# The expert biases of a routed decoder layer: from one 128-row product behind each weight chunk to four 32-row products ahead of the chunks

## The edit

Four bias products in one place, two row groups, ahead of the chunks.

- `sel` has 64 rows instead of 128, with ones in row e and in row 32+e. To make it, a small tile `ident2` [64, 33] is computed once on VectorE, early in the kernel.
- `bup` has 64 partitions of 1024 columns: the gate half of `b_up` in partitions 0 to 31, the linear half in 32 to 63. Two loads bring them; the zeroing of the rest and its wait are gone.
- The bias products now stand ahead of a pair of chunks, in the new function `up_bias`, and open the accumulation (`start=True`). They have 32 array rows each: those with rows 0 to 31 write the gate's bank, those with rows 32 to 63 the bank of the linear half. In the narrow form there are four for a pair of chunks (two row groups, two column groups), in the wide form two.
- The wait for `glu_out` moves from between chunks 2 and 3 to ahead of chunk 2.

```
-        sel = sb("sel", [P, SLOTS])
+        sel = sb("sel", [2 * NE, SLOTS])
+        ident2 = sb("ident2", [2 * NE, NE + 1])
-        bup = hT[:, :, :].rearrange("p k n -> p (k n)")[:, 0:2 * D]
+        bup = hT[:, :, :].rearrange("p k n -> p (k n)")[0:2 * NE, 0:D]
...
             pool.wait_ge(h2_turned, 2 * NJ)
-            pool.memset(bup, 0.0).then_inc(bup_clear, 1)
-            pool.wait_ge(bup_clear, 1)
-            pool.dma_start(bup[0:NE, :], b_up[0]).then_inc(ld_bup, 16)
+            for half in range(2):
+                pool.dma_start(bup[half * NE:(half + 1) * NE, :], b_up[0, :, half * D:(half + 1) * D])\
+                    .then_inc(ld_bup, 16)
...
+            link(V.tensor_tensor(ident2[:, :], ident[0:2 * NE, 0:NE + 1], ident[0:2 * NE, NE:2 * NE + 1], ALU.add))
...
             def sel_for(e):
-                V.tensor_scalar(sel[:, :], ones[:, :], ident[:, bass.ds(e, 1)], None, ALU.mult)\
+                V.tensor_scalar(sel[:, :], ones[0:2 * NE, :], ident2[:, bass.ds(e, 1)], None, ALU.mult)\
                     .then_inc(sel_ready, 1)
...
+            def up_bias(h, width):
+                tiles = SLOTS // width
+                cols = COLS // tiles
+                for a in range(tiles):
+                    at = h * COLS + a * cols
+                    for part in range(2):
+                        rows_of = slice(part * NE, (part + 1) * NE)
+                        pe.matmul(ps[a * width:(a + 1) * width, UP_BANKS[2 * h + part], 0:cols],
+                                  sel[rows_of, 0:width], bup[rows_of, at:at + cols], start=True, stop=False)
...
-                                        start=(k == 0), stop=(k == KT - 1 and bias_at is None))
-                if bias_at is not None:
-                    for a in range(tiles):
-                        at = bias_at + a * cols
-                        ins = pe.matmul(ps[a * width:(a + 1) * width, UP_BANKS[j], 0:cols],
-                                        sel[:, 0:width], bup[:, at:at + cols], start=False, stop=True)
+                                        start=(k == 0 and not biased), stop=(k == KT - 1))
...
             def up(n, turn, u, h, width):
+                if h == 1:
+                    pe.wait_ge(glu_out, 2 * n + 1)
+                up_bias(h, width)
                 for j in (2 * h, 2 * h + 1):
                     expert_chunk_landed(turn, u, j)
-                    if j == 3:
-                        pe.wait_ge(glu_out, 2 * n + 1)
-                    products(u, j, width, turned_tokens(hgT, width), (0, D, COLS, D + COLS)[j])
+                    products(u, j, width, turned_tokens(hgT, width), True)
```

More of the change, by code:

```diff
@@ L203, in build @@
         ld_bup = sem("ld_bup")
-        bup_clear = sem("bup_clear")
         sel_ready = sem("sel_ready")
@@ L1128, in tile_of, with products @@
                 return m // blocks, m % blocks
-            def products(u, j, width, tokens, bias_at=None):
+            def up_bias(h, width):
[7 more added lines that the diff above has]
+                                  sel[rows_of, 0:width], bup[rows_of, at:at + cols], start=True, stop=False)
+            def products(u, j, width, tokens, biased=False):
                 slot = EXPERT_RING[(u * EXPERT_CHUNKS + j) % NRING]
@@ L1234, in expert_pass @@
                 sized(last, lambda width: combine(p * GAT + NE, p * GAT + NE + 1, width))
-            pe.wait_ge(ld_bup, 16)
+            pe.wait_ge(ld_bup, 32)
             pe.wait_ge(turn_clear, 1)
```

## The program it belongs to

```
def expert_block(args):
    xk, e = args
    a = xk @ w_up[e] + b_up[e]                        # 1024 -> 2048
    a_glu = jnp.minimum(a[:, :D_EXPERT], SWIGLU_LIMIT)
    a_lin = jnp.clip(a[:, D_EXPERT:], -SWIGLU_LIMIT, SWIGLU_LIMIT)
    o = a_glu * jax.nn.sigmoid(SWIGLU_ALPHA * a_glu) * (a_lin + 1)
    return o @ w_down[e] + b_down[e]                  # 1024 -> 1024
```

## The kernel as it stood

| what | value |
|---|---|
| executions | 1618.4, 1611.12, 1618.02 us |
| median | 1618.02 us |
| profiled execution, from the first to the last instruction | 1613.8 us |
| what lies around that span in the profiled execution | not given |
| mean granted clock of TensorE (1 is 2.4 GHz) | 0.955 |
| TensorE busy | 1422.7 us, 88% |
| experts in the trace | 27 narrow, 5 wide |

### Its profile

How to read it: one execution, slowest core, us unless ns; L and a number is a source line. 1 busy time by engine, 2 the same in 40 slices (tenths; PEclk the granted TensorE clock), 3 DMA queues, 4 the chain that set the end, 5 groups by cost and what they waited for, 6 DMA issues and landing times.

```text
span 1613.8 us, 24505 instructions
## 1 busy us (share of the span) xinstructions
PE 1422.7 (88%) x9490; PEld 874.0 (54%) x9491; DVE 515.6 (32%) x1339; ACT 272.7 (17%) x454; POOL 24.2 (2%) x43
## 2 busy tenths in 40 slices
PE   5799897799997999899979997999799999979995
PEld 4577676344554544445545554555455455545553
DVE  2279523221232321222222332332222222323333
ACT  1111201110111111111211111122121112111113
POOL 1030000000000000000000000000000000000000
PEclk9799997799998999999999998999899999989998
DMA  8934757055797986758997998999799689989930
GB/s 293 354 114 150 275 210 261 7 209 212 280 357 279 358 291 239 284 209 313 361 370 285 377 378 291 354 378 370 284 359 353 229 309 359 379 313 333 376 128 31
DMA packets 225563, 456.35 MB, mean 283 GB/s; under 512 B 4992, under 2 KB 5624, under 8 KB 225365
## 3 DMA queue, kind: packets, MB, share of 16 engines
q1 hardware_dynamic: 225050, 452.74, 77.7%
q0 software_dynamic: 160, 1.00, 0.2%
q10 hardware_dynamic: 203, 0.22, 0.0%
HBM read 452.54 MB, written 2.01 MB: 282 GB/s over the span
## 4 chain that ended last, share of the span: by engine, by line
PE 71%; issue 6%; ACT 5%; DVE 2%; DVEq 0%; ACTq 0%
PE ps L1138 50%; PE ps L1112 7%; PE ps L1192 7%; PE ps L1144 4%; ACT ufull L546 2%; ACT sq L528 1%; ACT sq L550 1%; PE ps L1223 1%; DVE uv L869 1%; PE ps L1093 0%; PE ps L1062 0%; PE ps L948 0%; PE ps L1252 0%; PE ps L1070 0%; DVE hT L897 0%
## 5 line engine op out<-in xcount | busy, mean ns | idle before, releaser
L1138 PE MATMUL ps<-ring,sq 128*64 128x256 f32 (+1 forms) x2848 | 398.4, 397 | 25.9 <-ACT sq L550 25.9
L1138 PEld LDWEIGHTS ps<-ring,sq 128*64 128x64 f32 (+1 forms) x2848 | 230.0, 141 | 175.1 <-issue 88.4
L843 DVE TENSOR_SCALAR sg<-ps 128x512 f32<-128x512 f32 x64 | 44.3, 692 | 611.2 <-PE ps L1144 611.2
L1138 PE MATMUL ps<-ring,ufull 128*64 128x256 f32 (+1 forms) x1408 | 198.5, 400 | 14.4 <-ACT ufull L546 14.4
L1138 PEld LDWEIGHTS ps<-ring,ufull 128*64 128x64 f32 (+1 forms) x1408 | 117.2, 142 | 89.1 <-issue 48.7
L542 ACT ACTIVATE pbuf<-sg 128x512 f32<-128x512 f32 x64 | 40.4, 631 | 628.2 <-DVE sg L843 628.2
L1138 PE MATMUL ps<-pbuf,sq 128*64 128x256 f32 (+1 forms) x464 | 84.9, 472 | 65.8 <-issue 65.8
L1112 PE MATMUL ps<-rows,ufull 128*64 128x256 f32 (+1 forms) x732 | 121.6, 412 | 5.2 <-issue 5.2
L1192 PE MATMUL ps<-ufull,sq 64*128 64x288 f32 (+1 forms) x528 | 122.7, 443 | 3.3 <-ACT sq L550 1.6
L986 PE MATMUL ps<-hT,ring 128*128 128x288 f32 x448 | 113.2, 415 | 10.9 <-DVE hT L643 9.2
L846 DVE TENSOR_SCALAR wpool<-ps 128x512 f32<-128x512 f32 x64 | 44.3, 692 | 242.8 <-PE ps L1144 242.8
(11 more groups left out here) (200 smaller groups left out, 972.1 us busy)
## 6 DMA issues: line engine op xcount, KB each, us to landing
ring<-in_w_up_dram SPq DMA_DIRECT2D x96, 2048.0 KB, 11.3
ring<-in_w_down_dram SPq DMA_DIRECT2D x48, 2048.0 KB, 10.4
pbuf<-in_w_up_dram SPq DMA_DIRECT2D x16, 2048.0 KB, 8.0
sg<-in_w_up_dram SPq DMA_DIRECT2D x16, 2048.0 KB, 10.8
ring<-in_w_ada_dram SPq DMA_DIRECT2D x12, 2048.0 KB, 10.5
pbuf<-in_w_down_dram SPq DMA_DIRECT2D x8, 2048.0 KB, 10.4
sg<-in_w_down_dram SPq DMA_DIRECT2D x8, 2048.0 KB, 11.8
ring<-in_w_in_dram SPq DMA_DIRECT2D x7, 2048.0 KB, 20.2
```

What stands on the lines that cost most here:

```text
L843: V.tensor_scalar(glu, ps[:, UP_BANKS[2 * h], :], LIMIT, None, ALU.min)\
L1138: ins = pe.matmul(ps[a * width:(a + 1) * width, UP_BANKS[j], 0:cols], tokens(k), w[:, k, a * cols:(a + 1) * cols], start=(k == 0), stop=(k ...
```

## Measured

Change in run time: -1.6%.

| | before | changed |
|---|---|---|
| median | 1618.21 us (4 runs, 1611.12 to 1619.69) | 1587.75 us (4 runs, 1587.39 to 1589.92) |
| profiled span | 1613.8 us | 1586.1 us |
| ratio | 1 | 0.9841, 95% interval 0.9819 to 0.9862 |

The ratio is the one on record; it isn't the quotient of the two medians, which is 0.981, and the spans give 0.983. One of the four executions before lies 7 us under the other three, so the gain is known as 1.6 to 1.9%, no closer. A second measurement of both gave 0.9829 (0.9804 to 0.9853), with spans of 1614.0 and 1586.0 us. By the medians 30.3 us are won over the three runs that the forecast started from, by the spans 27.7 us; in the later comparisons the kernel before had medians of 1613.9, 1615.9 and 1614.8 us, so the three runs lay somewhat high. The forecast was 21.5 us.

A forecast was written before the change was run, and what follows sets the result against it. TensorE's own sequence was taken as the bound. Removing 63.3 us of bias and adding back 0.58 us per narrow half and 1.05 per wide left 14.9 + 6.6 = 21.5 us: 1618.0 - 21.5 = 1596.5 us, range 1586 to 1610.

The forecast's parts named there:

- What is removed: Old bias products in the experts: 1.71 us in each of 27 narrow, 3.42 us in each of 5 wide, 63.3 us together.
- Four at once: In a narrow half, all four 32-row bias products run together on TensorE, taking 0.43 us.
- A: Rival: 32-row groups run one after another, a narrow half costs 1.86 us; time 1674 us, slower; 7%.
- B: Rival: only two bias products run at once, a narrow half costs 1.01 us; time 1620 us, no change; 8%.
- rival D: Smaller gain: a group of four takes longer than 0.58 us in all; time 1604 to 1606 us, still faster; 12%.
- The fee for a change of tiling: Switching TensorE between 32-row and 128-row products costs 0.15 us in a narrow half, read from gather's 32-row pair.
- The group at h=0: Bias ahead of an expert's first chunk pair: way into 32-row tiling hidden, way out new; 0.58 us in narrow form.
- The wide group: Bias products of a wide half: 1.05 us including the tiling change, saving 1.32 us per expert, 6.6 us over five.
- The jump: Loop's jump back, once in four experts, 6.42 us in the median: cost stays, as does the work at low clock.
- Ahead of and behind the experts: Bias loading and setup stay 13 us early before the experts; behind the last expert product, 0 us change.
- The moved wait: TensorE's wait for `glu_out` ahead of chunk 2 costs nothing: VectorE finishes bank 0 early, with 7 us of cover.
- The stream: Weight loads in a narrow expert rise from 375 to 381 GB/s, costing nothing thanks to 39 us of lead.

## Review

### Why the prediction was right, point by point

- **The bound.** Right. Nothing that was hidden came to the fore, not even with the bias left out.
- **What is removed.** Right: 1.71 us forecast, 1.72 us by the kernel with no bias.
- **Four at once.** Right, and it was the bold step, since the trace had only halves of the array. Two groups of four take 0.43 us more than one; with one row group the first chunk product starts 1.00 us after the first bias record instead of 0.59 us. Rivals A (0.43 us apiece) and B (0.86 us) fall. The Trainium skill's 3.07 times ("TensorE: Matmul & The Clock Gate", Measured speedup vs the span model), which stood beside rival D, was measured on another shape; here the step of four is 0.43 us where one product alone fills 0.43 us, so for this kernel the measurement decides for four times.
- **The fee for a change of tiling.** Right in size: 0.15 us forecast, 0.16 us by the doubled group. That a change of mode drains the engine (the Trainium skill, "TensorEngine Tiling (Array Packing)", Key Properties) agrees with it: between and behind the chunks the fee is paid twice, 0.73 and 0.74 us.
- **The group at h=0.** The first mis-sized term. I took 0.58 us; it is 0.49 us, because the first bias product starts 1.08 us after the engine ran empty where the first chunk product needed 1.19 us. The whole-array bias ahead of the chunks shows the same 0.11 us. It would make 3 us in 27 experts. What shortens the start was not isolated; in the new order the bias stands ahead of the register instruction for the chunk's wait.
- **The wide group.** Mis-sized too: 0.88 to 0.94 us at h=0 and 0.94 us at h=1 instead of 1.05. At h=1 it starts beside the last transpose, in the same tiling of 32 rows. That is some 1.2 us over five experts.
- **The jump.** I expected 4.6 us from the seven experts behind it and 3.3 us came. With the price of the bias itself taken off, their sum lies between 4.3 us under (group behind) and 4.7 us over (one row group) that of the changed kernel, and with it the sums of several expectations were off. Part of it is the time at 1.2 GHz behind the jump, which I had taken to stay the same. The jump itself costs what it did: 6.45 us in the median, 6.42 before.
- **Ahead of and behind the experts.** Put at nothing; it gave some 4.6 us, repeated in two profiles each. The end was 2.6 us shorter, and up to the end of expert 0 it was 2.0 us more than forecast, of which gather's earlier start (298.8 instead of 300.4 us) makes 1.6. Cause open, as above; it has no part in the mechanism that I argued, and that it came on the gain's side was luck.
- **The moved wait.** Hidden, as said: no row of the changed kernel's waits names VectorE's gate step for TensorE.
- **The stream.** Hidden, as said. Over a narrow expert it ran at 381 GB/s, the rate forecast, to set beside the earlier trace rows:

```profile
757.48:790.38 32.90, 31.11 (x259) 18.82 (x259) 11.09 (x27) 6.75 (x11) 0.00 (x0) 1.00 1.04 381
```

Of the 8.8 us between forecast and median, 6.3 are in the table of spans; the rest is that the three runs before lay above the later ones. Of the 6.3 us, 3.0 are the mis-sized terms of the experts away from the jump and 4.6 lie ahead of and behind the experts, less 1.3 at the jump. The median stands 1.8 us above the low end of the range, 1586 us. That end stood for changes of tiling that hide entirely, and they don't: a doubled group shows 0.16 us for them. So the path was right, and where in the range the number fell is for the larger part not owed to it.

### What to carry to other kernels

A small product that only needs 32 rows was worth moving to its own row group only where another one ran in the neighbouring group at the same moment; on one row group it cost as much as with 128 rows, and the change of tiling on top. Put such a group where the engine comes out of an idle stretch or of work in the same tiling, and ahead of the accumulation rather than behind it, so that the reader of the first bank isn't kept waiting. Before trusting a sum of instruction times, look at the engine's idle time in front of the block: here a wait for a bank that the block doesn't write, and two register loads too many, were worth another 24 us.

### What the runs showed of the hardware that I had not expected

- Two row groups of 32 and two column groups of 64 ran four float32 products in the time of one: 0.43 us for 256 columns each.
- With 2 us of products on a single row group, the granted clock fell to 1.2 GHz for some 3 us in the middle of two of the three wide experts away from the jump, once behind 0.80 us of idling and once behind none, and cost each some 1.65 us. With the same idling and a group as long it also stayed up, in the same run and with the doubled group on two row groups (55.8 us for these experts, no more than expected).
- In the wide form a group of products could start 0.33 us after the first of three transposes while the last was running, where both used the tiling 32\*128. In the narrow form, 32\*64 behind that transpose, it started after 0.55 us.
- Kernels that differ by a few instructions differed by up to 9 us in the sum of the seven experts behind the loop's jump back, beyond what the edit itself cost, and one expert behind it took 43.78 or 45.64 us in two profiles of the same kernel.
